# A decoder trunk on one core: the first two conditioning vectors computed in two wide slices, behind the first two weight units

## The edit

Each vector's slices become 512 features wide and half as deep: a load is now 512 columns of 512 rows (`q`, `v`, `h` in `load_slice`), again 1 MB, now in rows of 512 values. There are two steps `q` in place of four, each for four tiles. A step takes four loads: two halves of the shift, two halves of the scale. PE does 4 matmuls of 512 columns for a load and fills a whole bank, so the turn writes to bank 4 or 5 in place of the same bank, and does 4 x 128 features. `wide_part`, 512 columns of `z`, takes the place of `part` for the two copies of a step. On SP units 0 and 1 are requested ahead of all slices. On ACT and DVE the splits of units 0 and 1 come ahead of the first copy. DVE does the sample columns first and then signals each tile on its own (`tile_full`), in turn with the low parts. PE runs step 0, waits for unit 1, products of tiles 0 to 3, step 1, products of tiles 4 to 7. `QUARTER` keeps the old width for the other vectors.

```diff
-    SLICE = 2 * P
+    QUARTER = 2 * P
+    SLICE = 4 * P
     SLICES = D // SLICE
+    SLICE_TILES = SLICE // P
+    PIECES = 2 * HALVES
@@ sync
-                c, first = i % ADA_SLOTS, i % 2 * D + i // 2 * SLICE
+                q, v, h = i // PIECES, i // HALVES % 2, i % HALVES
+                c, first = i % ADA_SLOTS, v * D + q * SLICE
                 if i >= ADA_SLOTS:
                     sync.wait_ge(ada_used, i - ADA_SLOTS + 1)
                 sync.dma_start(ada_raw[:, c].rearrange("p (k d) -> p k d", d=SLICE),
-                               w_ada[0].rearrange("(k p) d -> p k d", p=P)[:, :, first:first + SLICE])\
+                               w_ada[0].rearrange("(h k p) d -> h p k d", h=HALVES, p=P)[h, :, :, first:first + SLICE])\
                     .then_inc(ada_landed[c], 16)
             sync.dma_start(x_rows[:], ...).then_inc(x_landed, 16)
-            for i in range(2 * SLICES):
+            load_unit(0)
+            load_unit(1)
+            for i in range(SLICES * PIECES):
                 load_slice(i)
-                if i == 1:
-                    load_unit(0)
-                    load_unit(1)
@@ tensor
+                for v in range(2):
+                    b = bank[6 + v]
+                    for h in range(HALVES):
+                        i = q * PIECES + v * HALVES + h
+                        src = ada_raw[:, i % ADA_SLOTS]
+                        pe.wait_ge(ada_landed[i % ADA_SLOTS], (i // ADA_SLOTS + 1) * 16)
+                        for k in range(DT // HALVES):
+                            mm = pe.matmul(b[32 * k:32 * k + 32, :], cT[:, h * (DT // HALVES) + k, :],
+                                           src[:, k * SLICE:(k + 1) * SLICE], start=h == 0, stop=h == HALVES - 1,
+                                           tile_position=(0, 32 * k))
+                        mm.then_inc(ada_used, 1)
+                for v in range(2):
+                    pe.wait_ge(slice_part, 2 * q + v + 1)
+                    if q:
+                        pe.wait_ge(slice_read, 2 * q + v - 1)
+                    elif v:
+                        pe.wait_ge(bias_read, 1)
+                    else:
+                        pe.wait_ge(init_read_act, DT // 2)
+                    for j in range(SLICE_TILES):
+                        mm = pe.matmul(bank[4 + v][:, 32 * j:32 * j + 32], wide_part[:, j * P:(j + 1) * P],
                                        sum_w[:], start=True, stop=True)
                     mm.then_inc(slice_out, 1)
             def first_units():
                 slices(0)
                 pe.wait_ge(init_read, 1 + DT // 2)
+                ready(pe, 1)
+                for k in range(SLICE_TILES):
+                    products(0, 0, k)
+                slices(1)
+                for k in range(SLICE_TILES, DT):
+                    products(0, 0, k)
@@ scalar
+            def slice_copy(s):
+                act.wait_ge(ada_used, HALVES * (s + 1))
+                if s:
+                    act.wait_ge(slice_out, s)
+                act.activation(wide_part, bank[6 + s % 2][:], ACT.Copy).then_inc(slice_part, 1)
             def slice_high(q):
-                act.wait_ge(sample_full, q + 1)
-                for m in (2 * q, 2 * q + 1):
+                for m in range(SLICE_TILES * q, SLICE_TILES * (q + 1)):
+                    act.wait_ge(tile_full, m + 1)
                     act.activation(m_hi[:, m], sq[:, m], ACT.Copy).then_inc(m_hi_done, 1)
-            slice_copy(0)
-            slice_copy(1)
             split(0)
-            slice_high(0)
             split(1)
-            for q in range(1, SLICES):
+            for q in range(SLICES):
                 slice_copy(2 * q)
                 slice_copy(2 * q + 1)
                 slice_high(q)
@@ vector
+                own.then(dve.tensor_tensor(sq[:, t, TP:T], x[:, t, TP:T], coef[:, 0, t, 1:C], ALU.mult))
+                own.then(dve.tensor_tensor(sq[:, t, TP:T], sq[:, t, TP:T], coef[:, 1, t, 1:C], ALU.add))
+                def full(m):
+                    dve.tensor_scalar(sq[:, m, 0:TP], x[:, m, 0:TP], coef[:, 0, m, 0:1], coef[:, 1, m, 0:1],
+                                      ALU.mult, ALU.add).then_inc(tile_full, 1)
+                def low(m):
                     dve.wait_ge(m_hi_done, m + 1)
                     dve.tensor_tensor(m_lo[:, m], sq[:, m], m_hi[:, m].bitcast(F32), ALU.subtract)\
                        .then_inc(m_ready, 1)
+                full(first)
+                for m in range(first + 1, first + SLICE_TILES):
+                    full(m)
+                    if m == first + 1:
+                        dve.wait_ge(tile_full, m)
+                    low(m - 1)
+                dve.wait_ge(tile_full, first + SLICE_TILES)
+                low(first + SLICE_TILES - 1)
-            slice_input(0)
             split(0)
-            slice_low(0)
             split(1)
-            for q in range(1, SLICES):
+            for q in range(SLICES):
                 slice_input(q)
-                slice_low(q)
             split(2)
```

More of the change, by code:

```diff
@@ L123, in trunk @@
         m_lo = sb("m_lo", [P, DT, T], F32R)
+        wide_part = z[:].rearrange("p m t -> p (m t)")[:, 0:SLICE]
         with ExitStack() as c1:
@@ L238, in trunk @@
         slice_read = sem("slice_read")
+        bias_read = sem("bias_read")
+        tile_full = sem("tile_full")
         bias_out = sem("bias_out")
@@ L510, in vector_half @@
                         for g in range(4):
-                            first = k % 2 * D + g * SLICE
-                            mm = pe.matmul(b[32 * g:32 * g + 32, 0:SLICE], cT[:, k, :],
-                                           ada_raw[:, c, first:first + SLICE], start=k == 0, stop=k == DT - 1,
+                            first = k % 2 * D + g * QUARTER
+                            mm = pe.matmul(b[32 * g:32 * g + 32, 0:QUARTER], cT[:, k, :],
+                                           ada_raw[:, c, first:first + QUARTER], start=k == 0, stop=k == DT - 1,
                                            tile_position=(0, 32 * g))
@@ L527, in vector_turn @@
                 for h in range(HALVES):
-                    mm = pe.matmul(b[:, SLICE + h * 4 * C:SLICE + (h + 1) * 4 * C], part[:, h * P:(h + 1) * P],
+                    mm = pe.matmul(b[:, QUARTER + h * 4 * C:QUARTER + (h + 1) * 4 * C], part[:, h * P:(h + 1) * P],
                                    pick[:].rearrange("p g c -> p (g c)"), start=True, stop=True)
@@ L583, in first_units @@
                 pe.wait_ge(init_read, 1 + DT // 2)
-                pe.wait_ge(init_read_act, DT // 2)
-                ready(pe, 0)
-                for q in range(1, SLICES):
[L587 to L593, removed]
+                ready(pe, 1)
[4 more added lines that the diff above has]
+                    products(0, 0, k)
             def up_phase(l, f, vector):
@@ L807, in vector_copy @@
                 act.wait_ge(ada_used, (a + 1) * CHUNKS)
-                act.activation(part[:], bank[6 + a % 2][:, 0:SLICE], ACT.Copy).then_inc(part_ready, 1)
+                act.activation(part[:], bank[6 + a % 2][:, 0:QUARTER], ACT.Copy).then_inc(part_ready, 1)
             def beside(g):
@@ L845, in high @@
                     if m == 0:
-                        act.wait_ge(sample_full, n + 1 + SLICES)
+                        act.wait_ge(sample_full, n + 1)
                         act.activation(m_hi[:, :, TP:T], sq[:, :, TP:T], ACT.Copy).then_inc(m_hi_done, 1)
@@ L1059, in slice_input @@
             def slice_input(q):
[L1061 to L1064, removed]
+                first = SLICE_TILES * q
+                t = slice(first, first + SLICE_TILES)
+                for v in (S1, SC1):
+                    turned = bank[4 + v][:, 0:SLICE_TILES * 32].rearrange("p (m c) -> p m c", c=32)[:, :, 0:C]
+                    dve.wait_ge(slice_out, 2 * q + v + 1)
                     dve.tensor_tensor(coef[:, 1 - v, t], turned,
-                                      bias_mod(0)[:, v, t].unsqueeze(2).broadcast_to([P, 2, C]), ALU.add)\
+                                      bias_mod(0)[:, v, t].unsqueeze(2).broadcast_to([P, SLICE_TILES, C]), ALU.add)\
                        .then_inc(slice_read, 1)
@@ L1069, in slice_input @@
                 dve.wait_ge(init_read_act, DT // 2)
-                for m in (2 * q, 2 * q + 1):
-                    own.did(dve.tensor_scalar(sq[:, m, 0:TP], x[:, m, 0:TP], coef[:, 0, m, 0:1], coef[:, 1, m, 0:1],
-                                              ALU.mult, ALU.add))
                 own.then(dve.tensor_tensor(sq[:, t, TP:T], x[:, t, TP:T], coef[:, 0, t, 1:C], ALU.mult))
[L1074 to L1078, removed]
+                own.then(dve.tensor_tensor(sq[:, t, TP:T], sq[:, t, TP:T], coef[:, 1, t, 1:C], ALU.add))
[3 more added lines that the diff above has]
+                def low(m):
                     dve.wait_ge(m_hi_done, m + 1)
@@ L1125, in normalise @@
```

(6 more changed lines are left out.)

2 lines of the change are left out of this document (1 added, 1 removed).

## What the kernel has to compute

```
def modulate(x, shift, scale):
    return x * (1.0 + scale[:, None, :]) + shift[:, None, :]

def layer(x, c, ...):
    mod = (jax.nn.silu(c) @ w_ada + b_ada).reshape(B, N_MOD, D_MODEL)
    s1, sc1, g1, s2, sc2, g2, s3, sc3, g3 = [mod[:, k] for k in range(N_MOD)]
    h = modulate(x, s1, sc1)
    x = layer_norm(ALPHA * x + 0.5 * (1.0 + g1)[:, None] * swiglu(h, ffn1_wgu, ffn1_wdown), ln_g[0], ln_b[0])
    ...
```

## The kernel as it stood

| | |
|---|---|
| three runs | 1025.25, 1025.51, 1030.49 us |
| median | 1025.51 us |
| profiled execution | 1025.79 us, of which the span of instructions is 1023.6 us |
| PE busy | 996.9 us, 97% of the span |
| DVE, ACT, POOL busy | 59%, 44%, 11% |
| mean granted TensorE clock | 0.990 |
| HBM read | 232.06 MB, 228 GB/s over the span |

### Its profile

How to read it: one execution, slowest core, us unless ns; L and a number is a source line. 1 busy time by engine, 2 the same in 40 slices (tenths; PEclk the granted TensorE clock), 3 DMA queues, 4 the chain that set the end, 5 groups by cost and what they waited for, 6 DMA issues and landing times. The chain is left out here.

```text
span 1023.6 us, 19644 instructions
## 1 busy us (share of the span) xinstructions
PE 996.9 (97%) x8536; PEld 939.8 (92%) x8536; DVE 608.5 (59%) x920; ACT 455.2 (44%) x550; POOL 115.8 (11%) x171
## 2 busy tenths in 40 slices
PE   5999999999999999999999999999999999999996
PEld 3799999998988999999989999999898899999995
DVE  2356554557898755454567545455689866555474
ACT  3244443334494545342345444433448554444332
POOL 1060000000610430000006000000060043000000
PEclk9799999999999999999999999999999999999998
DMA  9998887876639797868677796858563967664521
GB/s 294 330 311 243 287 248 271 309 274 205 253 109 316 235 296 209 285 195 290 204 211 238 211 319 175 309 181 306 173 224 116 300 184 210 186 185 158 183 93 43
DMA packets 266935, 234.59 MB, mean 229 GB/s; under 512 B 7327, under 2 KB 249113, under 8 KB 266834
## 3 DMA queue, kind: packets, MB, share of 16 engines
q1 hardware_dynamic: 265024, 230.74, 71.8%
q0 software_dynamic: 1792, 2.54, 0.9%
q10 hardware_dynamic: 34, 0.07, 0.0%
HBM read 232.06 MB, written 1.78 MB: 228 GB/s over the span
## 5 line engine op out<-in xcount | busy, mean ns | idle before, releaser
L485 PE MATMUL bank<-m_hi,w_hi 128*128 128x264 f32 x1664 | 477.8, 287 | 2.4 <-DVE w_lo L1015 2.0
L486 PE MATMUL bank<-m_lo,w_hi 128*128 128x264 f32 x1664 | 472.9, 284 | 0.0
L487 PE MATMUL bank<-m_hi,w_lo 128*128 128x264 f32 x1664 | 472.4, 284 | 0.0
L1015 DVE TENSOR_TENSOR w_lo<-raw,w_hi 128x2048 fp32r<-128x2048 f32 (+3 forms) x154 | 333.5, 2166 | 213.5 <-ACT w_hi L804 212.9
L804 ACT ACTIVATE w_hi<-raw 128x2048 fp32r<-128x2048 f32 (+2 forms) x156 | 280.1, 1797 | 180.4 <-PE bank L487 157.4
L485 PEld LDWEIGHTS bank<-m_hi,w_hi 128*128 128x128 f32 x1664 | 314.5, 189 | 11.1 <-issue 7.1
L486 PEld LDWEIGHTS bank<-m_lo,w_hi 128*128 128x128 f32 x1664 | 314.8, 189 | 0.1
L487 PEld LDWEIGHTS bank<-m_hi,w_lo 128*128 128x128 f32 x1664 | 313.4, 188 | 0.0
L485 PE MATMUL bank<-h_hi,w_hi 128*128 128x264 f32 x672 | 193.8, 288 | 0.0
L487 PE MATMUL bank<-h_hi,w_lo 128*128 128x264 f32 x672 | 191.0, 284 | 0.0
L486 PE MATMUL bank<-h_lo,w_hi 128*128 128x264 f32 x672 | 190.8, 284 | 0.0
(11 more groups left out here) (207 smaller groups left out, 535.9 us busy)
## 6 DMA issues: line engine op xcount, KB each, us to landing
raw<-in_ffn_wgu_dram SPq DMA_DIRECT2D x168, 512.0 KB, 5.2
ada_raw<-in_w_ada_dram SPq DMA_DIRECT2D x72, 1024.0 KB, 9.4
raw<-in_ffn_wdown_dram SPq DMA_DIRECT2D x48, 512.0 KB, 3.5
raw<-in_ffn_wdown_dram SPq DMA_DIRECT2D x48, 384.0 KB, 4.3
raw<-in_w_in_dram SPq DMA_DIRECT2D x24, 512.0 KB, 4.4
raw<-in_w_out_dram SPq DMA_DIRECT2D x16, 384.0 KB, 5.9
raw<-in_w_out_dram SPq DMA_DIRECT2D x8, 256.0 KB, 6.7
x_rows<-in_x_prompt_dram SPq DMA_DIRECT2D x1, 1024.0 KB
```

Of the source, the lines that this page charges most:

```text
L485: pe.matmul(out, hi, r_hi, start=start, stop=False)
L486: pe.matmul(out, hi, r_lo, start=False, stop=False)
L487: mm = pe.matmul(out, lo, r_hi, start=False, stop=stop)
L1015: dve.tensor_tensor(w_lo[:, g % SLOTS, 0:n], raw[:, g % SLOTS, 0:n], w_hi[:, g % SLOTS, 0:n].bitcast(F32), ALU.subtract).then_inc(lo_split, 1)
```

## A guess before measuring

PE, busy 97% of the span, was taken as the bound. Unit 2 starting 3.3 us later plus 2.0 us for the clock's fall in step 1 gave 5.3 us on 1025.5: 1030.8 us, 8-in-10 range 1026.8 to 1033.0.

## On the chip

| | before | after |
|---|---|---|
| median of 16 runs each, us | 1026.84 (1025.25 to 1030.49) | 1031.70 (1031.10 to 1033.82) |
| profiled execution, its span, us | 1025.79, 1023.6 | 1031.96, 1029.4 |
| mean granted TensorE clock | 0.990 | 0.993 |

What follows compares the result with a forecast made beforehand.

Steps and rivals of the forecast that it cites:

- Loads: Step 0's four loads in 2 KB rows: 387 GB/s, 2.71 us each against 3.01, gaining 1.2 us; last lands at 25.2.
- Splits: Units 0 and 1 on ACT and DVE: split by about 22.5, hidden; PE's wait of 3.69 us for unit 0 goes.
- Step 0: Turn, copy, turn in a row behind the last load: products start at 33.8 against 31.00, loss so far 2.8 us.
- Tiles 0 to 3: Products behind step 0: 5.86 us plus 2.0 us for 4.5 us at the low clock, ending at 41.7.
- Step 1 and its clock: Tiles 4 to 7 start at 50.45; the clock falls in a 5.05 us pause of PE, costing 2.0 us more.
- Rival 1: The clock holds in step 1, as turns keep PE at work for half the pause: +3.3 us, 1028.8 us; chance 0.28.
- Unit 2: PE starts unit 2 at about 56.35 against 53.09, 3.3 us later if the clock holds; its fall adds 2.0 us.
- Rival 2: PE at the high clock from the slices on: unit 2 1.4 us earlier, 1024.1 us; with one fall 0.6 later; chance 0.10.
- The end of this stretch is set by PE, not by DMA: Start, up to unit 2: PE waited for a slice only once, 0.41 us, for slice 3 at 26.42.
- nothing is moved: Behind unit 2: all engines follow PE, so the rest of the span stays as long as before, to some tenths.

Runs made afterwards that it cites:

- e3: Changed kernel with unread matmuls added on PE in step 1, 4 behind turn 0 and 13 behind turn 1: 1029.49 us, ratio 1.0019 to the kernel before.
- e12: Changed kernel with unread matmuls added on PE in step 0 and nothing else: 1027.62 us, ratio 1.0001 to the kernel before.
- e4: Kernel before with units 0 and 1 requested and split first, still four steps of 256 columns: 1029.37 us, ratio 1.0013 to the kernel before.
- e6: Changed kernel with turn 0 ahead of the last load's matmuls, step 1 covered by products, unread matmuls in step 0: 1026.77 us, ratio 0.9989 to before.
- e11: Kernel before with vector 2's second half requested behind unit 7 in place of unit 4: 1026.05 us, ratio 0.9990 to the kernel before.

## Afterwards

### Why the prediction was right

It gave 1030.8 us; the median is 1031.7, and the change is 4.9 us by the medians, 4.0 by the ratio, against a sum of 5.3; in the profiled executions PE begins unit 2 5.5 us later. Step by step:

- *Loads.* Three waits 2.71 us apart at 387 GB/s, the estimate between 1 KB and 4 KB rows in both numbers; load 3 at 25.22 (25.2).
- *Splits.* Done at 22.05 and hidden; no wait for unit 0 or 1.
- *Step 0.* Turn, copy, turn as drawn, the copy 0.60 us; first product at 33.94 (33.8). The two turns took 1.92 us each, a little under the 2.1; the way from the second turn to the product took 2.27 us of PE's idling, a little more than the 1.95. These cancel by luck.
- *Tiles 0 to 3.* Low level for 4.3 us from the first product (4.5); step 1 begins at 41.88 (41.7).
- *Step 1 and its clock.* Tiles 4 to 7 at 50.54 (50.45). The clock fell, and for 4.8 us, which at 0.45 is 2.2 us (2.0); e3 measured the same 2.2 by taking the fall away. That the turns would not hold the clock, the step which the first rival doubted, is shown by after against e3.
- *Unit 2* at 58.63 (58.35).

Rival 1 is e3, where its condition was made true: it gave 3.3 over before, and e3 measured 2.7 by the medians, 2.0 by the ratio and 2.8 at the first landmark. Rival 2's condition was made true in step 0 by e12, and its places came out at once: products at 31.21 (31.2), tiles 4 to 7 at 45.83 (45.8). The clock fell once on the way, and the low level up to 49.5 cost 1.7 us. For that case the prediction has "0.6 later", which fits as later than the kernel before (its 1.4 us earlier and its 2.0 for a fall); the 49th start from 45.83 on, PE's start on unit 2, is at 53.29, 0.2 later than 53.09. Without the fall, the 1.4 us would probably have met the step that was left out: "The end of this stretch is set by PE, not by DMA" is true only for the kernel as it was. The stretch behind unit 2 has a second bound, unit 5's DMA, and the prediction's "nothing is moved" behind unit 2 overlooked it. e4 and e6 ran into it; after doesn't: its PE is 5.5 us late, and vector 2 is requested 1.6 us earlier there. The scatter of the kernel before goes with the place of vector 2 in the queue (e11); by it the median of three runs, 1025.51, lay 1.3 us under that of sixteen. The 0.9 us between forecast and time are this 1.3, less the 0.4 by which the sum was too large by the medians; that they partly cancel is luck as well.

### What to carry to other kernels

Fewer and wider steps save nothing if the chain at the end of a step (matmuls, copy, turn, modulation) then stands alone on the path: put the products of one step beside the chain of the next, and count a pause of PE twice if the clock falls in it or behind it, once as time and once as the clock that it costs. Before a gain at one place is written down, look in the trace for the wait that is already there a little behind it: here a load that was late for an engine with time to spare (ACT, 2.73 us) ate 3.4 us of a gain (e6). And work that nobody reads can be worth its place if it holds the clock through a pause that can't be covered.

### What the runs showed of the hardware

- The granted clock in the records stood at 1.00 up to the first recorded fall even where PE ran at the low level: after shows 1.00 from 33.9 to 38.2 while products started 0.22 us apart, the distance of the 0.50 stretch at 50.5.
- Rows of 2 KB moved at 387 GB/s, on the straight line per row that 512 bytes, 1 KB and 4 KB give.
- A pause of 5.1 us with the 16 matmuls of two turns, 32 columns each, in it let the clock fall, in the pause in after and only behind its end in e12; with 17 products of 264 columns added it held (e3).
- A unit asked for earlier landed later: requested at 53.06 in the kernel before, behind the 4 MB of vector 2 (from 44.60 on), unit 5 was taken up as it landed, at 66.41; requested at 56.09 in after, where vector 2's loads had been requested from 43.01 on, it landed within 6.8 us of its requests, and ACT took it up at 68.89 without a wait.
